# Routing tokens in three groups beside the mixer's output projection, computed by column halves, in an encoder layer with 32 experts

## The diff under test

The output projection goes by column halves: all five tiles of the left half of w_o, then all five of the right half. Each half tile is added to h, squared for the norm, turned, and its part of the router's logits is accumulated. The norm weight is multiplied into the router's matrix early, the root enters as a factor on the logits. Tiles 0 and 1 are routed together, then tile 2, then tiles 3 and 4, so the first two groups are routed while the right half is still being computed. What is gathered are plain rows of h; the norm weight is multiplied in as VectorE takes the turned rows out of PSUM (ScalarE did that copy before), and the root goes through the table as a scale on SiLU and on the up product. The table of gather rows is finished ahead of that of the shares; blocks beyond the first of each expert are set up in a branch that is taken only if there are any. The places and the order of the first loads change. GpSimd no longer copies row numbers, and the indirect DMAs read columns of idx themselves.

```diff
-THIRD_SLOTS = [5, 6, 0, 1, 2, 3, 4, 7, 8, 9, 10]
+THIRD_SLOTS = [5, 6, 4, 0, 1, 2, 3, 9, 7, 8, 10]
+PASSES = [(0, 1), (2,), (3, 4)]
...
# SyncE: loads and stores
             load_third("gate", 0)
             load_third("up", 0)
+            sp.wait_ge(merged, 2 * COLS)
+            sp.wait_ge(state_stored, 32)
+            load_third("down", 0)
+            sp.wait_ge(o_made, TILES)
+            load_third("gate", 1)
+            load_third("up", 1)
             for t in range(TILES):
                 n = TOK_ROWS[t]
-                sp.wait_ge(h_ready, t + 1)
-                sp.dma_start(y_rows[t * P:t * P + n, :], h[0:n, t, :]).then_inc(y_stored, 16)
-            sp.wait_ge(o_made, TILES)
-            load_third("down", 0)
-            for kind in KINDS:
-                load_third(kind, 1)
+                sp.wait_ge(h_half, TILES + t + 1)
+                sp.dma_start(h_rows[t * P:t * P + n, :], h[0:n, t, :]).then_inc(h_stored, 16)
+            sp.wait_ge(o_made, 2 * TILES)
+            load_third("down", 1)
             load_third("gate", 2)
-            sp.wait_ge(hn2_ready, TILES)
+            load_third("up", 2)
+            sp.wait_ge(h_stored, 16 * TILES)
             sp.wait_ge(y_stored, 16 * TILES)
-            load_third("up", 2)
+            sp.wait_ge(hsq, 2 * TILES)
+            sp.wait_ge(hT_made, 2 * TILES)
             load_third("down", 2)
-            sp.wait_ge(table_out, 1)
             load_third("gate", 3)
+            sp.wait_ge(shares_out, 1)
             load_third("up", 3)
...
# TensorE: output projection and routing
+            for j in range(2):
+                high, low = high_low(("wo", j))
+                for t in range(TILES):
+                    part = j * TILES + t
+                    if part >= 4:
+                        pe.wait_ge(h_half, part - 3)
                     for k in range(KD):
...
+                        last = rows_of(banks(part % 4, 0, BANK, n), merged_hi[:, k, c:c + n], ...)
+                        if part >= 1 and k == 2:
+                            turn_half(part - 1)
+                        if part >= 1 and k == 5:
+                            route_half(part - 1)
+                        if part == TILES + 3 and k == 6:
+                            count_ranks(0)
+                        if part == 2 * TILES - 1 and k == 4:
+                            pe.wait_ge(shares_in, 1)
+                            tabled(0, 0, 3).then_inc(rows_tabled, 1)
+                        if part == 2 * TILES - 1 and k == 6:
+                            count_ranks(1)
+                    last.then_inc(o_made, 1)
+            turn_half(2 * TILES - 1)
+            route_half(2 * TILES - 1)
+            rows_tabled_of(1)
+            count_ranks(2)
+            rows_tabled_of(2)
...
-            pe.wait_ge(table_out, 1)
+            pe.wait_ge(shares_out, 1)
+            pe.wait_ge(ctl_ready, 1)
             pe.wait_ge(gathered[0], 16)
             turn_x(0)
...
# VectorE: order of the work
+            for part in range(TILES):
+                take_half(part)
+                link(mean_of_left(part))
+            for t in (0, 1):
+                take_half(TILES + t)
+                link(inverse_root(t))
+            take_half(TILES + 2)
+            choose(0)
+            link(inverse_root(2))
+            slots(0)
             dve.wait_ge(route_e, 1)
+            shares(0, 2)
+            share_values(0).then_inc(shares_in, 1)
+            take_half(TILES + 3)
+            choose(1)
...
+            link(inverse_root(3))
+            take_half(TILES + 4)
+            slots(1)
+            link(inverse_root(4))
+            choose(2)
+            slots(2)
+            dve.wait_ge(rows_tabled, 3)
+            dve.tensor_scalar(idx[:, 0:EXPERTS], banks(6, 0, EXPERTS), -1.0, unused[:, :], ALU.mult,
+                              ALU.add).then_inc(table_out, 1)
+            dve.wait_ge(route_e, 3)
+            shares(2, TILES)
+            share_values(1)
+            share_values(2).then_inc(shares_in, 1)
...
+            dve.wait_ge(shares_tabled, 1)
+            dve.tensor_copy(wgt[:, :, 0:EXPERTS], ...).then_inc(shares_out, 1)
...
+            dve.sem_inc(ctl_ready, 1)
+            def take_x(e, odd):
+                dve.wait_ge(eT_made, e + 1)
+                dve.tensor_tensor(xT[:, odd, :, :, :], ps[:, odd, :]..., gain_e[:, :]..., ALU.mult).then_inc(eT_out, 1)
...
+            take_x(0, 0)
             for e in range(EXPERTS):
-                take_up(e, e % 2, up_half_of(e))
+                take_up(e, e % 2, wgt[:, 1, e:e + 1], up_half_of(e))
+                if e + 1 < EXPERTS:
+                    take_x(e + 1, 1 - e % 2)
                 take_hidden(e, e % 2)
...
# GpSimd: stores and gathers
             for t in range(TILES):
                 n = TOK_ROWS[t]
-                pool.wait_ge(hn2_ready, t + 1)
-                pool.dma_start(hn_rows[t * P:t * P + n, :], hn2[0:n, t % 2, :]).then_inc(hn_stored[t % 2], 16)
+                pool.wait_ge(h_half, TILES + t + 1)
+                pool.dma_start(y_rows[t * P:t * P + n, :], h[0:n, t, :]).then_inc(y_stored, 16)
+            pool.wait_ge(h_stored, 16 * TILES)
...
-            def gather(e, odd, done):
-
-                pool.tensor_copy(in_rows[:, odd, :], idx[:, bass.ds(e, 1)]).then_inc(ins_ready, 1)
-                reached(ins_ready, e + 1)
+            def gather(rows, odd, done):
+
                 pool.indirect_dma_start(out=xg[:, odd, :], out_offset=None, in_=hn_dram,
-                                        in_offset=bass.IndirectOffsetOnAxis(ap=in_rows[:, odd, :].bitcast(U32), axis=0),
+                                        in_offset=bass.IndirectOffsetOnAxis(ap=rows.bitcast(U32), axis=0),
```

More of the change, by code:

```diff
@@ L148, in build @@
         iota_r = sb("iota_r", [P, 2 * SLOTS])
+        iota_g = sb("iota_g", [P, EXPERTS])
         iota_j = sb("iota_j", [P, J - 1])
+        iota_x = sb("iota_x", [1, EXTRA])
         token = sb("token", [P, TILES])
-        half = sb("half", [P, 1])
-        empty = sb("empty", [P, 1])
+        unused = sb("unused", [P, 1])
         stat = sb("stat", [P, 4, 8])
@@ L218, in build @@
         place[0] += 4 * SLOT
-        gain_ffn = sb("gain_ffn", [P, D])
-        square2 = sb("square2", [P, D], BF16)
         top = max(top, place[0])
-        slot_at = [4 * SLOT * i for i in range(RING)] + [u_off - base + 4 * SLOT * i for i in range(NT - RING)]
+        slot_at = [4 * SLOT * i for i in range(4)] + [67584, 67584 + 4 * SLOT]
+        slot_at += [u_off - base + 4 * SLOT * i for i in range(NT - RING)]
+        assert base + slot_at[5] + 4 * SLOT <= base + 6 * 4 * SLOT + 4 * KW * P
         assert base + slot_at[-1] + 4 * SLOT <= 229344
[L224 to L236, removed]
+        slot_hot = sb("slot_hot", [P, 4, 2 * SLOTS])
+        slot_hot_b = sb("slot_hot_b", [P, 2, 2 * SLOTS])
+        pair_val = sb("pair_val", [P, 4, 3, EXPERTS])
+        pair_val_b = sb("pair_val_b", [P, 2, 3, EXPERTS])
+        lg8 = sb("lg8", [P, 2, 8])
+        lge = sb("lge", [P, 2, EXPERTS])
+        fm = sb("fm", [P, 2, EXPERTS])
+        best_g = sb("best_g", [P, 2, 8])
+        best_e = sb("best_e", [P, 2, 8])
+        at_g = sb("at_g", [P, 2, 8], U32)
+        at_e = sb("at_e", [P, 2, 8], U32)
+        assert place[0] <= 229344, place[0]
+        place[0] = base + 4 * 4 * SLOT
         cnt = sb("cnt", [P, EXPERTS])
@@ L239, in build @@
         ebase = sb("ebase", [P, 2, EXPERTS])
[L240 to L245, removed]
+        etab = nc.alloc_sbuf_tensor_at("etab", [1, EXTRA, EXPERTS], BF16, offset=place[0])
         steps_e = sb("steps_e", [P, EXPERTS, J - 1])
-        val = sb("val", [P, TOP, TILES, 2])
@@ L248, in build @@
-        etab = sb("etab", [1, EXTRA, EXPERTS])
+        place[0] += 160
         efin = sb("efin", [1, 1 + EXTRA])
[L250 to L255, removed]
+        assert place[0] <= base + slot_at[4]
+        place[0] = base + slot_at[3]
+        x_prod = sb("x_prod", [P, TILES * TOP, EXPERTS])
@@ L256, in build @@
+        x_base = sb("x_base", [P, TILES * TOP])
+        x_steps = sb("x_steps", [P, TILES * TOP, J - 1])
+        x_blk = sb("x_blk", [P, TILES * TOP])
+        x_past = sb("x_past", [P, TILES * TOP])
+        x_hot = sb("x_hot", [P, TILES * TOP, 2 * SLOTS])
+        x_blk_hot = sb("x_blk_hot", [P, TILES * TOP, EXTRA])
+        x_val = sb("x_val", [P, TILES * TOP, 3, EXTRA])
+        assert place[0] <= base + slot_at[3] + 4 * SLOT
         place[0] = u_off - 4 * KD * ALL
         hidT = sb("hidT", [P, KF // 2, 2, SLOTS])
+        hT = nc.alloc_sbuf_tensor_at("hT", [P, 2, KD // 2, P], F32, offset=place[0])
@@ L266, in build @@
+        hot_b = sb("hot_b", [P, TILES, EXPERTS], BF16)
+        hot_before = sb("hot_before", [P, EXPERTS], BF16)
+        prod = sb("prod", [P, 4, EXPERTS])
+        rank = sb("rank", [P, TILES * TOP])
+        pick = sb("pick", [P, TILES * TOP])
+        group_of = sb("group_of", [P, TILES])
+        eg = sb("eg", [P, TILES, GROUPS])
```

(257 more changed lines are left out.)

352 lines of the change are left out of this document (152 added, 200 removed).

## What the kernel has to compute

```python
def trunk_layer(h, ...):
    ...
    h = h + merged @ w_o                          # 1024 x 1024, 576 tokens
    h = h + hier_moe(rms_norm(h, norm_ffn), ...)
    return h, k, v, new_pool

def rms_norm(x, g):
    y = x * rsqrt(mean(x * x, axis=-1) + eps)     # root of the row, then norm weight g
    return y * g

def hier_route(hf, ...):
    cg = hf @ w_rg + b_rg                         # 4 groups
    g_idx = argmax(cg);  p_g = softmax(cg)[g_idx]
    fe = (hf @ w_re + b_re)                       # 4 x 8 experts
    top_p, top_i = top_k(softmax(fe[g_idx]), 2)
    return g_idx * 8 + top_i, top_p / sum(top_p) * p_g

# each expert, on its own tokens:
    (silu(x @ w_gate[e]) * (x @ w_up[e])) @ w_down[e]     # matrices of 1024 x 512 floats
```

## The kernel as it stood

| | before |
|---|---|
| time, median of 3 | 978.6 us (977.21 to 982.04) |
| profiled execution, its time / its span | 977.08 / 975.3 us |
| PE busy | 828.8 us (85%) |
| DVE, ACT, POOL busy | 257.6, 217.6, 141.6 us |
| mean granted TensorE clock | 0.947 |
| DMA queue of the matrices (q1) | 230.24 MB, 59.2% of 16 engines' span |
| expert matrices (gate, up, down) | 31 issues of 2048 KB each and the last expert in halves |

### One profiled run, no edit

How to read it: one execution, slowest core, us unless ns; L and a number is a source line. 1 busy time by engine, 2 the same in 40 slices (tenths; PEclk the granted TensorE clock), 3 DMA queues, 4 the chain that set the end, 5 groups by cost and what they waited for, 6 DMA issues and landing times.

```text
span 975.3 us, 11061 instructions
## 1 busy us (share of the span) xinstructions
PE 828.8 (85%) x4600; PEld 524.6 (54%) x4600; DVE 257.6 (26%) x487; ACT 217.6 (22%) x398; POOL 141.6 (15%) x232
## 2 busy tenths in 40 slices
PE   2999997999999999995299999787779777887873
PEld 1777894888889998874233333332323332332331
DVE  3565228454554464325400000000000000000000
ACT  3342235444444343111011111110101010101010
POOL 4010034000000001000122222211111111211111
PEclk9999999999999999997599999999989998999897
DMA  8232113112123434616999999999999999999991
GB/s 248 89 137 87 49 45 97 37 33 66 33 66 94 145 105 144 259 78 240 419 401 411 410 413 412 409 411 413 410 411 415 417 416 407 416 408 414 416 401 47
DMA packets 70305, 251.81 MB, mean 258 GB/s; under 512 B 7553, under 2 KB 32161, under 8 KB 45680
## 3 DMA queue, kind: packets, MB, share of 16 engines
q1 hardware_dynamic: 58544, 230.24, 59.2%
q0 software_dynamic: 10384, 19.82, 7.2%
q10 hardware_dynamic: 1328, 1.05, 0.4%
HBM read 242.82 MB, written 15.59 MB: 265 GB/s over the span
## 4 chain that ended last, share of the span: by engine, by line
PE 79%; issue 8%; DVE 7%; ACT 3%; DMA 2%; POOL 1%; SPq 0%; DVEq 0%; POOLq 0%; ACTq 0%
PE ps L1373 25%; PE ps L1066 16%; PE ps L1394 12%; PE ps L1035 4%; PE ps L1036 4%; PE ps L1037 4%; PE ps L1058 3%; DMA ring<-in_w_in_dram 2%; PE ps L1380 2%; DVE hid L1794 1%; PE ps L1159 1%; ACT silu L980 1%; PE ps L1235 1%; PE ps L1212 1%; PE ps L1306 1%
## 5 line engine op out<-in xcount | busy, mean ns | idle before, releaser
L1373 PE MATMUL ps<-whole,xT 128*64 128x512 f32 x1024 | 247.5, 639 | 48.3 <-issue 47.5
L1373 PEld LDWEIGHTS ps<-whole,xT 128*64 128x64 f32 x1024 | 90.1, 147 | 202.9 <-issue 202.9
L1394 PE MATMUL ps<-whole,hidT 128*64 128x512 f32 x512 | 116.9, 597 | 18.0 <-issue 16.9
L1794 DVE TENSOR_TENSOR hid<-silu,ps 128x256 f32<-128x256 f32 x32 | 13.5, 421 | 433.9 <-ACT silu L980 433.9
L1394 PEld LDWEIGHTS ps<-whole,hidT 128*64 128x64 f32 x512 | 40.2, 136 | 72.7 <-issue 72.0
L1066 PE MATMUL ps<-hn_hi,gate_high 128*128 128x288 f32 x256 | 77.2, 301 | 1.5 <-ACT mixedT L914 1.5
L1066 PE MATMUL ps<-hn_lo,gate_high 128*128 128x288 f32 x256 | 75.6, 295 | 0.0
L1066 PE MATMUL ps<-hn_hi,gate_low 128*128 128x288 f32 x256 | 75.5, 295 | 0.0
L980 ACT ACTIVATE silu<-ps 128x256 f32<-128x256 f32 x32 | 12.3, 385 | 270.3 <-PE ps L1373 270.3
L732 POOL DMA_INDIRECT out_y_dram<-yb,out_rows x32 | 51.3, 1602 | 129.7 <-ACT yb L985 125.5
L1035 PE MATMUL ps<-ring_r,hn_hi 128*128 128x512 f32 (+1 forms) x120 | 49.2, 410 | 9.7 <-DVE ring_r L411 9.7
(11 more groups left out here) (270 smaller groups left out, 1165.4 us busy)
## 6 DMA issues: line engine op xcount, KB each, us to landing
whole<-in_w_gate_dram SPq DMA_DIRECT2D x31, 2048.0 KB, 34.8
whole<-in_w_up_dram SPq DMA_DIRECT2D x31, 2048.0 KB, 34.8
whole<-in_w_down_dram SPq DMA_DIRECT2D x31, 2048.0 KB, 35.2
ring<-in_w_in_dram SPq DMA_DIRECT2D x4, 2048.0 KB, 10.0
gate_raw<-in_w_in_dram SPq DMA_DIRECT2D x16, 512.0 KB, 4.2
ring<-in_w_o_dram SPq DMA_DIRECT2D x2, 2048.0 KB, 7.7
out_raw<-in_w_pool_out_dram SPq DMA_DIRECT2D x8, 256.0 KB, 4.6
out_raw<-in_w_sb_out_dram SPq DMA_DIRECT2D x8, 256.0 KB, 4.6
```

The costliest lines, as they stand in the source:

```text
L1373: last = pe.matmul(out, xT[:, odd, k % (KD // 2), k // (KD // 2), :], w, start=(k == 0), stop=(k == KD - 1), skip_group_check=True)
L1394: last = pe.matmul(banks(6 + odd, 0, BANK, SLOTS, s * SLOTS), hidT[:, k % (KF // 2), k // (KF // 2), :], w[:, k, s * HALF_D:(s + 1) * HALF ...
L1794: dve.tensor_tensor(hid[:, :], silu[:, :], ps[:, 2 + odd, up], ALU.mult).then_inc(hid_done, 1)
```

## Expected

From about 460 us to the last expert, loads of expert matrices were taken to bound the kernel. 15 us saved by early loads, less 5 us for the later projection end, gave about 10 us less: 969 us, range 962 to 977.

## On the chip

The kernel now needs 0.82% less time.

The changed kernel takes 970.45 us (median of 6, 968.99 to 972.94) where the kernel before took 977.9 us (median of 6, 976.21 to 982.04): ratio 0.9918, 95% interval 0.9898 to 0.9938, so 0.8% faster. The profiled execution took 970.93 us, its span is 969.2 us against 975.3 us.

The account below looks back on a forecast made before the run.

Parts of the forecast that it names:

- Three matrices, 15 us off: Expert loads: three matrices of 2.1 MB, loaded inside the output projection at 424 GB/s, take 15 us off.
- The projection's end, 5 us later: Output projection: turning and routing nine halves moves its end, and the remaining loads, to 452 to 453 us, 5 us later.
- The routing, first expert at about 475 us: After the projection: shorter routing starts the first expert's matmuls at about 475 us, from 487.71; saves nothing itself, but needed.
- the queue full until about 483 us: Queue of matrices: six started at 453 us keep it full until about 483 us; the next needs the first gate's place.
- The other side: Output projection: VectorE's choices hold TensorE until about 468 us, queue starts 20 us later, about 984 us; slower: chance 0.10.

## Afterwards

### Why the prediction was right, and which term was off

The forecast was 969 us, between 962 and 977, from one sum: three matrices of 2 MB moved into the output projection, where the DMA engines were mostly idle, 15 us, less the 5 us by which that stage becomes longer. Measured: 970.45 us against 977.9 us, so 7.5 us where about 10 were forecast. The mechanism held; the second term was too small.

**The main cause.** The kernel is faster because three of the 96 expert matrices (6.3 MB) now come in beside the output projection, and because the first expert begins early enough to free a place in SBUF before the loads have filled all the others. Neither does it alone: with the three loads put back behind the projection the kernel took 988.3 us, though the first expert still began at 477 us; with the loads left early and the routing made 12 us longer it took 980.2 us, and the queue of matrices stood dry for 7 us; with both undone 988.4 us. Only the two together give 970.45 us.

**Three matrices, 15 us off: right in size.** From the first load behind the projection to the end of the span passed 527.3 us before (975.3 less 447.97) and 513.5 us after (969.2 less 455.67), 13.8 us less; and with the three loads put back 526.5 us. The kernel before had lost about 0.7 us there to its own full places, the dip to 221 GB/s at 497 us. So the moved matrices are worth 13.0 us by the run that isolates them, or 15.3 us if one counts up to the last packet of the queue, against 15 in the sum. By the medians that run is 17.8 us slower than the changed kernel; what lies beyond the 13 to 15 us is not accounted for.

**The projection's end, 5 us later: mis-sized.** The first load behind it went out 7.7 us later (455.67 against 447.97 us), and its last product started 8.2 us later (453.94 against 445.74 us; the last add to h, now of half a row, takes 0.68 us where it took 1.22). Groups of TensorE's instructions in that stage (line, count, busy us and mean ns, idle time before and its releaser), kernel after from 382 to 455 us:

```profile
L1372 PE MATMUL ps<-router,hT 128*128 128x36 f32 (+1 forms) x72 | 8.5, 264 | 0.0
L1362 PE MATMUL ps<-ident,h 128*128 128x128 f32 (+1 forms) x36 | 6.0, 288 | 3.0 <-DVE h L1759 3.0
L1401 PE MATMUL ps<-pair_val,slot_hot 128*128 128x96 f32 x8 | 1.0, 271 | 0.0
L1430 PE MATMUL ps<-zeros 128*128 128x72 f32 (+1 forms) x6 | 0.8, 267 | 0.0
L1391 PE MATMUL ps<-hot_b,tri 128*128 128x32 bf16 x3 | 0.4, 181 | 0.0
L1389 PE MATMUL ps<-hot_b,ones 128*128 128x32 bf16 x3 | 0.4, 181 | 0.0
```

and kernel before from 382 to 447 us, which takes in 1 us of router products behind the last product of the projection:

```profile
L1306 PE MATMUL ps<-router,hn2T 128*128 128x36 f32 x58 | 6.8, 273 | 0.0
L1298 PE MATMUL ps<-ident,hn 128*128 128x128 f32 x32 | 4.2, 274 | 0.1
```

The busy times of neighbours overlap, so the parts are counted in the timelines, from the start of each group to the start of the next product. Turning and routing the nine halves took 11.0 us, where four turnings and three routings of whole tiles took 8.3: 2.7 us more. Zeroed banks, counts and the first table took 1.6 us. The product after an interruption mostly took 0.32 us to the next instead of 0.23 us, and there were 15 more of these: about 1.3 us. That is 5.6 us, near the estimate of 5. The other 2.4 us are waits for VectorE, at which the forecast put nothing: TensorE stood 2.2 us for the first half tile, which VectorE could not add before the input rows of h had landed at 390.6 us (the kernel before needed them only at 392.7 us), and 0.8 us for the ninth, because VectorE was then weighing the first group; the kernel before waited 0.6 us in the stage. Sum 8.0 us.

These are single executions. Counted from the first product of the projection, the first load behind it went out 67.5 us later in the kernel before, and 75.1 to 77.4 us later in the changed kernel and its four variants, 7.6 to 9.9 us more; the wait for the first half tile was 2.2 to 3.1 us in those five. So the term is too small in every one of them.

The span is what lies ahead of that load and what lies behind it, so the two parts must add up to its change: 13.8 less 7.7 is 6.1 us (975.3 less 969.2).

**The routing, first expert at about 475 us, needed but worth nothing by itself: right.** It was 475.43 us. With the three loads put back behind the projection, a routing 12 us longer changed the time by 0.1 us (988.39 against 988.28 us); with the loads early it cost 9.8 us. The forecast had the queue full until about 483 us by the six matrices behind the projection; by its own numbers the place came free no earlier, at 475 us and the 8.45 us of the first expert's product, so nothing was to spare. That there was some is luck: the six matrices last longer than the 30 us of the forecast, some 35 us from the first issue (460.5 to 496 us with the routing made 12 us longer), in part because the rate starts low (in the changed kernel the first 4 us move 213 GB/s, which is 2 us lost). That would be about 491 us in the changed kernel, and the place came free at 484.17 us. So about 7 us of slack were there, and the kernel with 4 us added shows no gap.

**The other side (VectorE's choices hold TensorE inside the projection until 468 us, 20 us late) did not come:** the waits for VectorE were 3.0 us, and only 0.8 us of them were for its choices and weights.

That VectorE now takes the turned rows out of PSUM and GpSimd copies no row numbers is not seen in the stage that the loads bound: between 600 and 700 us the DMA engines move 411 GB/s with TensorE busy for 80 us, where they moved 410 with 81. No run undid these parts, or the new order of the places, by itself.

The Trainium skill names it as the goal to keep the matmul engine as highly used as possible, and as the means to improve what blocks it on the critical path ("Perfetto Trace Analysis", section "Optimization Strategies"). The trace agrees with the second half: with the late loads TensorE began its first expert 11 us earlier than in the kernel before, and the kernel was 10 us slower, for what held up the rest was the queue of matrices.

### What to carry to other kernels

Where a stream of weights bounds the end, count the bytes that are still to come when the queue begins to run full, and look for idle DMA time ahead of it; every place that an earlier stage gives back sooner is worth its load time, less what the change costs that stage. Then check the second limit, the time at which the first consumer frees a place: as long as the queue lasts until then, a shorter path to the consumer saves nothing, and from there on the path counts, with the running out and the new start of the queue on top (here 7 us dry cost 9 us). A change that moves one of the two limits alone may be worth nothing or less.

### What the runs showed of the hardware

Turning and routing by halves costs TensorE about half: from its start to the start of the next product, a group of four transposes of 128x128 took 0.39 us where one of eight took 0.79 us, and eight router products with 36 columns 0.81 us where sixteen took 1.70 us. What is added is at the seam: the first product of 128x512 after such a group took 0.32 us to the next, the others 0.23 us.

A queue that starts from idle with several matrices of 2 MB is not at its rate at once: in the changed kernel the first 4 us moved 213 GB/s, with the DMA engines at a share of 0.89, and the next 10 us 403 GB/s. Stores of h and y ran beside them, and no run takes the two apart.

The part of the kernel ahead of the first load behind the projection varies between executions: that load went out at 455.7, 456.9, 457.3, 457.9 and 460.5 us in the changed kernel and its four variants, which is as much as some of the effects looked for. The stretch behind the load is the better measure, though what follows the last packet of the queue varied there too, between 18.9 and 21.2 us.
